# Moving the keys' cosine product to VectorE and re-ordering the splits of a two-layer block

## What was changed

The keys' cosine product goes from GpSimd to VectorE, behind the sine product. The shuffle of the keys is a step of its own (`key_turn`), and from the second head on it stands ahead of the second difference of the probabilities; it waits for the copy of the latent keys alone. On VectorE the sum of the rotated keys and the keys' low split each go ahead of the query's work that stood before them, except in the prologue, where the query's rotation goes ahead of the keys' low split; each half of the low split waits for its own half of the high split. On ScalarE the high split of the keys goes ahead of the query's. GpSimd splits the next key weights only when the low split of this head's keys is done. `EARLY_COPIES = 0` leaves the place of a copy as it was for all heads, since h starts at 1.

```diff
@@ on_scalar, head loop
             copy_transposed(g, 0)
+            key_high(h)
+            if h <= EARLY_COPIES:
+                copy_transposed(g, 2)
             query_high(h)
-            key_high(h)
             filler(h, 1)
-            copy_transposed(g, 2)
+            if h > EARLY_COPIES:
+                copy_transposed(g, 2)
             filler(h, 2)
@@ on_gpsimd
-        def key_cos(h):
-            pool.wait_ge(k_swapped, h + 1)
-            if h == 0:
-                pool.wait_ge(rope_in, 32)
-            nc.gpsimd.tensor_mul(straight[:], straight[:], rope[:, 0, :]).then_inc(k_cos, 1)
...
-        key_cos(0)
+        pool.wait_ge(k_lo_done, 2)
         split_low(("k", 1))
...
-            key_cos(h)
             if h < HEADS - 1:
+                pool.wait_ge(k_lo_done, 2 * h + 2)
                 split_low(("k", h + 1))
@@ on_vector
+        def key_turn(h):
+            dve.wait_ge(k_copied, 2 * h + 1)
+            nc.vector.stream_shuffle(turned[:, 0:L], straight[:], MASK_HALF_SWAP).then_inc(k_swapped, 1)
+
         def key_rope(h):
-            dve.wait_ge(k_copied, 2 * h + 2)
-            nc.vector.stream_shuffle(turned[:, 0:L], straight[:], MASK_HALF_SWAP).then_inc(k_swapped, 1)
             if h == 0:
                 dve.wait_ge(rope_in, 32)
             dve.wait_ge(k_swapped, h + 1)
             nc.vector.tensor_mul(turned[:, 0:L], turned[:, 0:L], rope[:, 1, :]).then_inc(k_sin, 1)
+            nc.vector.tensor_mul(straight[:], straight[:], rope[:, 0, :]).then_inc(k_cos, 1)
...
         def key_low(h):
-            dve.wait_ge(k_hi_done, 2 * h + 2)
             for mp in range(2):
+                dve.wait_ge(k_hi_done, 2 * h + mp + 1)
...
+        key_turn(0)
         key_rope(0)
         key_add(0)
+        query_rope(0)
         key_low(0)
-        query_rope(0)
         query_low(0)
@@ on_vector, head loop
             weigh(g, 1)
+            key_turn(h)
             difference(g, 1)
             key_rope(h)
+            key_add(h)
             query_rope(h)
             copy_transposed(g, 1)
-            key_add(h)
+            key_low(h)
             query_low(h)
-            key_low(h)
             copy_transposed(g, 3)
```

More of the change, by code:

```diff
@@ L62 @@
 LAST_BANKS = ((0, 1, 2), (3, 4, 5))
+EARLY_COPIES = 0
 KEY_STEPS = [(0, 1), (2, 3), (4, 5, 6), (7,)]
```

## What the kernel has to compute

```python
def apply_rope(x, cos, sin):
    return x * cos + rotate_half_axial(x) * sin

q = apply_rope((h @ w_q).reshape(B, L, ATT_HEADS, 2, ATT_DK), cos, sin)
k = apply_rope((h @ w_k).reshape(B, L, ATT_HEADS, 2, ATT_DK), cos, sin)
v = (h @ w_v).reshape(B, L, ATT_HEADS, ATT_DV)
kc = (hc @ w_k).reshape(B, Lc, ATT_HEADS, 2, ATT_DK)      # context keys: not rotated
vc = (hc @ w_v).reshape(B, Lc, ATT_HEADS, ATT_DV)
s = jnp.einsum('bhmqd,bhmkd->bhmqk', qb, k_all) * (ATT_DK ** -0.5)
p = jax.nn.softmax(s, axis=-1)
a = p[:, :, 0] - lam * p[:, :, 1]
o = jnp.einsum('bhqk,bhkd->bhqd', a, v_all)
```

## The kernel as it stood

| what | us |
| --- | --- |
| median of 3 runs (lowest, highest) | 509.44 (507.45, 509.52) |
| profiled execution | 510.05 |
| its span on the slowest core, core 3 | 508.3 |
| spans of the 8 cores | 501.9 to 508.3 |
| TensorE busy | 464.7 (91%) |
| VectorE busy | 341.2 (67%) |
| ScalarE busy | 245.9 (48%) |
| GpSimd busy | 168.2 (33%) |
| the mean granted clock of core 3 | 0.975 |

### Its profile

The page is one execution under the profiler, slowest core; times in us unless marked ns, Lnnn a source line. Parts: engine busy times, 40 slices in busy tenths (PEclk is TensorE's granted clock), DMA queues, the critical chain, the costliest instruction groups (busy, mean ns, idle before and its releaser), DMA issues.

```text
span 508.3 us, 8060 instructions; the slowest of 8 cores (501.9 to 508.3 us)
## 1 busy us (share of the span) xinstructions
PE 464.7 (91%) x3230; PEld 430.6 (85%) x3230; DVE 341.2 (67%) x448; ACT 245.9 (48%) x432; POOL 168.2 (33%) x116
## 2 busy tenths in 40 slices
PE   2298989997799989999999999999999999999993
PEld 2288879887789968988988997998998999999992
DVE  0266737578595876879767778776558345899744
ACT  2456854324454453373362473363356416878332
POOL 0766354015051402413501505501302523854123
PEclk9998889999599999999999999999999999999997
DMA  7977793034436213216404034402003995777201
GB/s 189 313 287 261 234 296 113 1 116 175 124 83 207 84 43 124 73 55 222 151 1 161 6 125 180 152 1 84 14 28 99 302 348 218 247 258 247 86 2 41
DMA packets 21204, 73.08 MB, mean 144 GB/s; under 512 B 2736, under 2 KB 4144, under 8 KB 21040
## 3 DMA queue, kind: packets, MB, share of 16 engines
q1 hardware_dynamic: 21168, 72.58, 43.6%
HBM read 72.05 MB, written 0.52 MB: 143 GB/s over the span
## 4 chain that ended last, share of the span: by engine, by line
PE 63%; DVE 13%; issue 8%; DMA 7%; POOL 5%; ACT 3%; SPq 0%; POOLq 0%; ACTq 0%; DVEq 0%
PE keep_ps L1168 16%; PE keep_ps L306 15%; PE keep_ps L297 14%; PE keep_ps L336 6%; PE keep_ps L368 4%; PE keep_ps L314 3%; DMA at_unit<-in_w_shift 3%; DMA at_unit<-in_mod_t 2%; POOL at_straight L777 2%; DVE at_prob L846 2%; DMA at_unit<-in_w_scale 2%; PE keep_ps L357 2%; DVE at_straight L814 2%; POOL at_prob L756 2%; POOL at_turned L777 1%
## 5 line engine op out<-in xcount | busy, mean ns | idle before, releaser
L306 PE MATMUL keep_ps<-at_wv_hi,at_h_hi 128*128 128x256 f32 x320 | 92.8, 290 | 1.1 <-ACT at_v L580 1.1
L306 PE MATMUL keep_ps<-at_wv_lo,at_h_hi 128*128 128x256 f32 x320 | 91.5, 286 | 0.0
L306 PE MATMUL keep_ps<-at_wv_hi,at_h_lo 128*128 128x256 f32 x320 | 91.3, 285 | 0.0
L756 POOL TENSOR_SCALAR at_prob<-at_prob,at_weight 79x1280 f32<-79x1280 f32 x16 | 21.3, 1334 | 164.6 <-DVE at_weight L840 164.2
L627 ACT ACTIVATE at_prob<-keep_ps,at_peak 79x1280 f32<-79x1280 f32 x28 | 37.2, 1327 | 79.1 <-DVE at_peak L831 43.6
L831 DVE TENSOR_REDUCE at_peak<-keep_ps 79x1 f32<-79x1280 f32 x32 | 47.5, 1486 | 39.7 <-PE keep_ps L336 39.7
L306 PEld LDWEIGHTS keep_ps<-at_wv_hi,at_h_hi 128*128 128x128 f32 x320 | 62.2, 194 | 2.1 <-ACT at_v L580 1.3
L306 PEld LDWEIGHTS keep_ps<-at_wv_hi,at_h_lo 128*128 128x128 f32 x320 | 63.0, 197 | 0.0
L306 PEld LDWEIGHTS keep_ps<-at_wv_lo,at_h_hi 128*128 128x128 f32 x320 | 62.1, 194 | 0.0
L297 PE MATMUL keep_ps<-at_h_hi,at_wk_hi 128*128 128x512 f32 (+1 forms) x192 | 49.4, 366 | 5.2 <-DVE at_h_lo L819 5.2
L1168 PE MATMUL keep_ps<-cf_h,cf_unit 128*128 128x158 f32 (+1 forms) x384 | 49.3, 290 | 0.5 <-ACT cf_h L1345 0.5
(11 more groups left out here) (197 smaller groups left out, 919.1 us busy)
## 6 DMA issues: line engine op xcount, KB each, us to landing
cf_unit<-in_w_f SPq DMA_DIRECT2D x40, 512.0 KB, 5.5
at_unit<-in_mod_t SPq DMA_DIRECT2D x32, 512.0 KB, 5.2
at_unit<-in_w_f SPq DMA_DIRECT2D x16, 512.0 KB, 3.7
st_xs<-in_x_t SPq DMA_DIRECT2D x8, 640.0 KB, 6.7
at_unit<-in_w_scale SPq DMA_DIRECT2D x8, 512.0 KB, 6.0
at_unit<-in_w_shift SPq DMA_DIRECT2D x8, 512.0 KB, 4.8
at_kv_raw<-in_w_k SPq DMA_DIRECT2D x8, 512.0 KB, 5.7
at_kv_raw<-in_w_v SPq DMA_DIRECT2D x8, 512.0 KB, 4.9
```

Source lines behind the costliest of these rows:

```text
L306: last = nc.tensor.matmul(out, h[:, kt, tok], w[:, kt // 4, cols], start=(kt == 0 and part == 0), stop=(kt == KT - 1 and part == 2))
L756: nc.gpsimd.tensor_scalar(prob[0:QROWS, 1 + i, :], prob[0:QROWS, 1 + i, :], weight[0:QROWS, i:i + 1], 1.0, ALU.mult, ALU.mult).then_inc(sc ...
```

## Measured

Change in run time: -1.3%.

| | before | after |
| --- | --- | --- |
| median us (lowest, highest) | 509.14 (507.45, 509.52) | 502.53 (500.88, 503.18) |
| profiled execution, us | 510.05 | 503.11 |
| its span on its slowest core, us | 508.3 (core 3) | 501.4 (core 4) |
| spans of the 8 cores, us | 501.9 to 508.3 | 493.7 to 501.4 |
| GpSimd busy, us | 168.2 | 142.7 |

After to before is 0.9872, with a 95% interval of 0.9837 to 0.9906: 6.5 us faster (4.8 to 8.3). VectorE took on the cosine product of eight heads, and is still busy 3.5 us less than before.

The account below looks back on a forecast made before the run. TensorE was taken to set the time through most of the attention stage, with gains only where it stands still. Terms 4 + 2 + 1.1 + 2.5 = 9.6 us, less 1 us for later loads, gave 501 us, range 496.5 to 506.

Parts of the forecast that it names:

- 4 us in this head: Turn of the first head to the second: copy about 2 us earlier and the 1.8 us gate-copy wait gone, 4 us.
- the late copy: VectorE's copy that TensorE awaits for 3.9 us in the first head's turn; claimed to come about 2 us earlier.
- its own terms: Same turn: two query products fall to 0.6 us; cosine product and key sum add 1.2 us each; shuffle fills 1.5 us gap.
- the second wait: TensorE's 1.8 us wait for ScalarE's gate copy in that turn; claimed gone, as ScalarE's key split starts 5 us earlier.
- The prologue, 1.1 us: Ahead of the first head's scores: TensorE's 1.1 us standstill counted as a gain of 1.1 us.
- The second head gives about 2 us in the same way: Second head: about 2 us gained in the same way as in the first head's turn.
- The clock, counted at 2.5 us of at most 3.8: Half clock from around 127 to about 138 us: a shorter wait may keep it up, up to 3.8 us, counted 2.5.
- I take off 1 us: Key weight split, now behind the keys' low split, delays the next loads by some 3 us; 1 us taken off.
- The rival, TensorE waiting for the low key weights in each head: Late split makes TensorE wait for weights or queued loads, 2 us in each of seven heads: 514 us; slower 0.05.

## Review

### Why the prediction was right

Forecast was 501 us, 8.6 us faster; measured were 502.53 us, 6.5 us faster (4.8 to 8.3). The main cause is the one named: VectorE and GpSimd hold each other off for whole instructions, and the change takes GpSimd's work out of the middle of VectorE's rotation of keys and queries, in front of a copy that TensorE waits for. In the turn of the first head the two short query products went from 2.12 and 2.46 us to 0.32 us each, TensorE's waits from 3.9 and 1.8 us to 0.9 and 1.2, and this head from 41.53 to 36.29 us. How the gain divides between quiet on GpSimd and the new orders depends on where one looks. In this head, which has three quarters of it, quiet alone (late split, cosine product moved, old orders) gave 2.95 us and the orders alone 1.53. The prologue (the stretch up to the first scores) gets its 1.2 us from either. In sum, the stretches give quiet alone 4.7 us and the orders alone 3.7; the totals give 3.5 us (2.2 to 4.7) and 4.5 us (3.5 to 5.6), measured on two chips. Which of the two is worth more over the whole kernel stays open.

- **"4 us in this head": right in size, but not made up as forecast.** The third window product, the last of the products with the window's columns in this head, came 4.14 us earlier. The forecast had the late copy 2 us earlier (its own terms, 4.0 less 2.4 plus the gap of 1.5, give 3) and the second wait, 1.8 us, gone. Measured from the head's last scores, the product that waits for the copy starts 2.5 us earlier (13.53 against 16.07). ScalarE's key split starts 5.4 us earlier, where 5 was forecast, but the query's high split of 1.3 us now stands between it and the gate copy that the window product waits for, so the second wait only fell to 1.2 us. The last 1 us came from the matmuls between the two waits, which the forecast did not count here: they ran at full clock (1.04 us for the product on the slowest core, against 1.92). Neither half of the change gives the 4.14 us alone. With the cosine product on VectorE and the split late, but the old orders, it came 2.80 us earlier; with the new orders and GpSimd's work as before, 1.00 us earlier.
- **The prologue, 1.1 us: right.** 1.16 us. The new orders alone gave 1.30 us there, and the cosine product on VectorE with the late split gave 1.15 us, so either does, and they don't add up.
- **"The second head gives about 2 us in the same way": the term that was most wrong.** It gave 0.53 us. The forecast gave no row for it; its rows were those of the slowest core of the kernel before, whose second head took 42.9 us, while the other seven took 39.7 to 41.5. On that core the chain of waits runs through 10.34 us for modulation rows from memory, which made VectorE late for the turn. So one core's late loads stood for the whole kernel.
- **The clock, counted at 2.5 us of at most 3.8: what the fall had cost was right, what the change got back of it was not.** With nothing but extra matmuls in TensorE's idle time, the kernel before had its clock at full in that head and the head took 39.01 us instead of 41.53: 2.5 us is what the fall had cost. In the changed kernel the way from the third window product to the next scores shrank by 1.10 us only. On two of eight cores the clock still fell, for 3.4 us instead of 10.2. On the other six it did not fall, and a new wait of 1.25 us took its place; both kinds of core need 4.7 us for this stretch, against 3.27 with full clock and no wait.
- **Not foreseen: the collision moved.** The late split now starts while VectorE makes the query's low split, of which one step took 2.36 us instead of 0.32; the copy behind it gives that wait of 1.25 us. With the split one step later the step took 0.32 us and the head 34.83 us.
- **"I take off 1 us" for later loads: no such loss in the changed kernel, but the danger was real.** Its second head got shorter, not longer. With the split another 1.4 us later, behind the query's low split, VectorE waited 2.87 us for a modulation row and the second head took 41.41 us instead of 39.75. The change stands close in front of that edge.
- **The rival, TensorE waiting for the low key weights in each head: nothing of it.** No such wait is among the waits after, and the heads from the third to the seventh take 39.47 to 39.77 us, against 39.46 to 39.80 before.

In sum: 4.14 + 1.10 + 1.16 + 0.53 and 0.24 us in later heads make 7.2 us by the stretches, against 8.6 forecast. The second head missed by 1.5 us and the clock by 1.4; of that, 1 us came back because the loss taken off for later loads did not occur, and 0.4 us from small terms. So that the sum came out this close is in part luck.

The Trainium skill, in the page "SBUF — State Buffer", section "SBUF: two separate sides", calls the ports that VectorE and GpSimd share an exclusive lock, which whichever starts first holds for its whole instruction while the other blocks; on VectorE's side it names, among others, instructions with two inputs in the on-chip memory, as all the held-up ones here have. The traces agree: three of VectorE's steps ended 0.18 us behind GpSimd's instruction (at 124.97, 127.35 and 133.10 us, against 124.79, 127.17 and 132.92). The Trainium skill, in the page "TensorE: Matmul & The Clock Gate", section "What's actually happening", has the clock set by how busy the engine has been of late. The traces agree: half clock (1.2 GHz) for 10.2 us after the 3.9 us wait, and full clock (2.4 GHz) in its place once matmuls filled the waits.

### What to carry to other kernels

If a short instruction of VectorE takes several times what its like takes, look at what GpSimd runs at that moment, and compare the two ends: if they agree to 0.2 us or so, as here, the cost is probably a collision. Move one of the two in time and see whether the long one falls to the length of its like; here it did each time. Then look at what the moved instruction now runs beside, and which loads are queued behind its end; here the first gave back 1.3 us, and the next step along gave back 1.7 us in the second head.

A stall of TensorE can cost more than its length, since the clock may fall behind it. And before a wait is counted as a gain, look at whether all cores have it.

### What the runs showed of the hardware

- The lock went both ways. GpSimd's cosine product, issued 0.19 us after a two-operand instruction of VectorE, took 4.70 us instead of 2.4: it ended 2.2 us behind VectorE's next such instruction, which had followed without a gap. So GpSimd, it seems, did not get in between the two.
- A collision costs by what is left of the other engine's instruction, not by the length of the one held up: products of 158 columns paid 1.8 and 2.1 us, as did a sum of 1024 columns (3.28 us instead of 1.21).
- The same program, with the same waits of TensorE (0.9 to 1.0 and 1.2 us), lost its full clock for 3.4 us on two cores and kept it on six. What decides between them was not tried.
- On one chip the granted clock was 0.81 for 4 to 15 us at a time late in the kernel, in all four kernels profiled there and with TensorE busy (14.00 of 14.00 us from 406 to 420 us on one core); the kernels profiled elsewhere show none of it. Compare such kernels by stretches that it does not touch, or with the kernel before on the same chip.
